# Two-layer hybrid decoder trunk: dilated queries stored by residue, key sums and block choice later, and the next layer's first projections and memory norm inside the end of the MLP

### Which function is being tuned?

```python
h = rms_norm(x, g_mix)
z = h @ w_in                       # q/k/v of 6 dilated heads, of 6 MoBA heads, q of 4 memory heads, 3 gates
gates = sigmoid(z[..., o3:])
o_a = dilated_mixer(rope(q_a) * scale, rope(k_a), v_a)   # (window, dilation) = (128,1), (512,4), (2048,16), 2 heads each
o_b = moba_attn(rope(q_b) * scale, rope(k_b), v_b)       # blocks of 256: own block and the top 3 past ones
o_m = memory_attn(q_m * scale, rms_norm(mem, g_mem), w_mkv)
y = gates[0] * (o_a @ w_pa) + gates[1] * (o_b @ w_pb) + gates[2] * (o_m @ w_pm)
x = x + y @ w_o
x = x + square(relu(rms_norm(x, g_mlp) @ w_up)) @ w_down
```

### Which lines change?

Four parts, all in the order or the layout of the work; no product is added or left out.

1. The queries of units 4 and 5 (d = 4 and 16) are written by residue: the last addition of the rotary embedding, on VectorE for one head and on GpSimd for the other, writes position p of the sequence to column (p mod d) * 2048/d + p div d. The score products then read 128 or 256 adjacent query columns (`qp`) and no longer every d-th one. The keys stay as they were and are read with a stride as stationary operand.
2. In the fills and in unit 0 the sum of a tile's keys (`km`) comes a group of projections later, and in phase 0 the steps of the block choice stand behind five steps of the fill (and the fill starts earlier in the phase) instead of ahead of it.
3. The projections of tiles 0 and 1 for unit 0 of the second layer are taken into the end of the first layer's MLP: from the item (7, 3) on, one step of theirs follows each up and each down tile (20 steps), and what is left of tile 1 comes after the MLP, without a norm beside it. Norms get three steps an up tile in the last group and two a down tile in the last item. For this the MLP's `uT` and `rT` lie in `oT` and not in `set0`, and in that stretch the up tiles use two banks of PSUM and the projections four others.
4. The memory norm of the second layer is queued in the first layer's MLP, from (1, 0) on, and not in the fill of unit 2.

```diff
     return np.ascontiguousarray(t.transpose(2, 1, 0, 3))
 
 
+def residues(row, tt, d):
+
+    return row.rearrange("p (r i) -> p i r", r=d)[:, tt * (512 // d):(tt + 1) * (512 // d), :]
+
+
 class Counts:
 
 
...
 
     steps = []
     bank_left = {}
-    rings = {"S": (0, 1, 2), "O": (3, 4), "P": (5, 6), "G": (7,), "M": (0, 1, 2, 3, 4, 5, 6), "E": (5, 6, 7), "H": (0, 1, 2, 3, 4), "U": (0, 1, 2, 3), "D": (4, 5, 6)}
+    rings = {"S": (0, 1, 2), "O": (3, 4), "P": (5, 6), "G": (7,), "M": (0, 1, 2, 3, 4, 5, 6), "E": (5, 6, 7), "H": (0, 1, 2, 3, 4), "U": (0, 1, 2, 3), "D": (4, 5, 6), "V": (0, 1), "X": (2, 3)}
     bank = {k: Ring(v, bank_left) for k, v in rings.items()}
     left = {k: {} for k in ("pT", "tmpA", "tmpB", "tmpC", "ob", "rc", "nq", "sq", "u", "r", "w")}
     sizes = {"pT": NPT, "tmpA": 2, "tmpB": 2, "tmpC": 2, "ob": 4, "rc": 2, "nq": 3, "sq": 2, "u": 2, "r": 2,}
...
                 bank_left[b] = (("qa", (l, u, hd, tq4)),)
 
     def unit_fill(l, u, wi, qover, vover):
-        pend = None
-        if u == 2:
+        pend = sums = None
+        if u == 2 and l == 0:
 
             for _ in norm_gen("mem", l, 0, 256, l * 3 + 1, (l, "mem"), lambda c: ("memload", l), to="P"):
                 yield 0.5
...
                 if pend is not None:
                     rope_add(pend)
                     yield 1
-                    if u < 3 and pend["which"] == 1:
-                        add("km", l=l, u=u, tt=pend["tt"])
+
+                    if sums is not None:
+                        add("km", l=l, u=u, tt=sums)
+                    sums = pend["tt"] if u < 3 and pend["which"] == 1 else None
                 pend = p
         toks = toks_of(u)
         yield from v_group(l, u, wi, 0, toks, 3, vover)
...
         for hd in range(2):
             if d == 16:
                 for r0 in range(0, 16, 4):
-                    subs = [dict(k=(r0 + j) * 1, st=r0 + j, nq=128, col=128 * j, vi=r0 + j, jk=0, gi=j) for j in range(4)]
+                    subs = [dict(st=r0 + j, qp=(r0 + j) * 128, nq=128, col=128 * j, vi=r0 + j, jk=0, gi=j) for j in range(4)]
                     out.append([dict(br="A", l=l, u=u, hd=hd, d=d, subs=subs, n=512, o={}, ofirst=True, olast=True, r0=r0, before=None)])
                 continue
             for r in range(d):
...
                         subs = []
                         for jk in (j0 + 2 * half, j0 + 2 * half + 1):
                             nq = 256 if jk < nblk - 1 else 128
-                            subs.append(dict(st=jk * 128 * d + r, nq=nq, col=256 * (jk % 2), vi=r * nblk + jk, jk=jk, gi=jk % 4))
+                            subs.append(dict(st=jk * 128 * d + r, qp=(r * nblk + jk) * 128, nq=nq, col=256 * (jk % 2), vi=r * nblk + jk, jk=jk, gi=jk % 4))
                         t = dict(br="A", l=l, u=u, hd=hd, d=d, subs=subs, n=subs[1]["col"] + subs[1]["nq"], o=o, ofirst=half == 0,
                                  olast=half == 1, st0=j0 * 128 * d + r, before=before if half == 0 else None)
                         before = t
...
         if fill is not None:
             fill.rest()
 
+    def first_unit(l, wu, tt, to, tp, qover, vover, beside=2):
+
+        bg_flush(tt)
+        for step in first_groups(l, wu, tt, to, tp, qover, vover):
+            for _ in range(beside):
+                bg_step()
+            yield step
+
+    def first_groups(l, wu, tt, to, tp, qover, vover):
+        pk = yield from qk_group(l, 0, wu, tt, 1, qover, to)
+        pq = yield from qk_group(l, 0, wu, tt, 0, qover, to)
+        rope_add(pk, tp, "tmpC")
+        yield from v_group(l, 0, wu, 4 * tt, toks_of(0), tt, vover, to)
+        rope_add(pq, tp, "tmpC")
+        add("km", l=l, u=0, tt=tt)
+
 
     add("init")
     for _ in range(2):
...
     for l in range(DEPTH):
         hv = (l, "x", 0)
         hm = (l, "x", 1)
-        wu = w_next(l, T_UNIT)
-        prev_end = last.get("down")
+        if l == 0:
+            wu = w_next(l, T_UNIT)
+            add("aug", l=l, which="set0", over=())
 
         freed = {tt: (("h", (hv, tt, 7)),) + ((("xst%d" % tt, l),) if l else ()) for tt in range(NT)}
-        add("aug", l=l, which="set0", over=(prev_end,) if prev_end else ())
         add("aug", l=l, which="mq", over=freed[0])
         add("aug", l=l, which="set1", over=freed[1])
-        qover = (prev_end,) if prev_end else ()
-        vover = (last["pv"],) if l else ()
-
-        def first_unit(tt):
-
-            to, tp = ("M", "M") if tt < 2 else ("P", "S")
-            bg_flush(tt)
-            for step in first_groups(tt, to, tp):
-                bg_step()
-                bg_step()
-                yield step
-
-        def first_groups(tt, to, tp):
-            pk = yield from qk_group(l, 0, wu, tt, 1, qover, to)
-            pq = yield from qk_group(l, 0, wu, tt, 0, qover, to)
-            rope_add(pk, tp, "tmpC")
-            add("km", l=l, u=0, tt=tt)
-            yield from v_group(l, 0, wu, 4 * tt, toks_of(0), tt, vover, to)
-            rope_add(pq, tp, "tmpC")
 
         if l == 0:
             for tt in range(NT):
                 bgq.append((tt, norm_gen("x", 0, tt, 512, 0, hv, lambda c, tt=tt: ("xpart%d" % (4 * tt + c // 2), 0))))
-        now(first_unit(0))
-        now(first_unit(1))
+        if l == 0:
+            fq, fv = (), ()
+            now(first_unit(0, wu, 0, "M", "M", fq, fv))
+            second = first_unit(0, wu, 1, "M", "M", fq, fv)
+        now(second)
         bg_flush(2)
-        attend(tiles_B(l, 0, 0, (0,)) + tiles_B(l, 0, 1, (0,)), Fill(first_unit(2), 24))
-        attend(tiles_B(l, 0, 0, (1,)), Fill(first_unit(3), 24))
+        attend(tiles_B(l, 0, 0, (0,)) + tiles_B(l, 0, 1, (0,)), Fill(first_unit(l, wu, 2, "P", "S", fq, fv), 24))
+        attend(tiles_B(l, 0, 0, (1,)), Fill(first_unit(l, wu, 3, "P", "S", fq, fv), 24))
         bg_flush()
         add("vones", l=l, over=freed[2])
 
...
                 next(put)
                 if u == 0:
 
-                    fill.gen = chain(select_steps(l, 0), fill.gen)
+
+                    fill.gen = chain(islice(fill.gen, 5), select_steps(l, 0), fill.gen)
+                    fill.done = -9
                 attend(tiles, fill, put, (7, 12, 14, 16) if u == 0 else (16, 18, 20, 22))
             else:
                 if ph + 1 < 6:
...
             add("memload", l=l + 1, over=(last["mixp"],))
         prev = None
         wU = wD = None
+        turn_of_layer = None
+        if l + 1 < DEPTH:
+
+            add("aug", l=l + 1, which="set0", over=(wo_end,))
         for item in [(g, tt) for g in range(8) for tt in range(NT)] + [None]:
             if item is not None:
                 g, tt = item
                 if g == 0:
                     bg_flush(tt)
+                if (g, tt) == (1, 0) and l + 1 < DEPTH:
+                    bgq.append(("mem", norm_gen("mem", l + 1, 0, 256, (l + 1) * 3 + 1, (l + 1, "mem"), lambda c: ("memload", l + 1))))
+                if (g, tt) == (7, 3) and l + 1 < DEPTH:
+
+                    wu = w_next(l + 1, T_UNIT, 1)
+                    fq, fv = (wo_end,), (last["pv"],)
+                    second = first_unit(l + 1, wu, 1, "X", "V", fq, fv, 0)
+                    turn_of_layer = chain(first_unit(l + 1, wu, 0, "X", "V", fq, fv, 0), second)
                 if tt == 0:
                     wU = w_next(l, T_MLP + 2 * g)
                 ui, ufree = ring["u"].take()
                 for j in range(4):
-                    b, bfree = bank["U"].take()
+                    b, bfree = bank["V" if turn_of_layer else "U"].take()
                     ri, free = ring["r"].take()
                     s = add("up", l=l, g=g, tt=tt, j=j, wi=wU, bank=b, bfree=bfree, ui=ui, ufree=ufree, ri=ri, free=free, over=wo_end)
                     bank_left[b] = (("relu", s["id"]),)
                     left["r"][ri] = (("u", s["id"]),)
                     w_over(wU, "up", s)
                     bg_step()
+                    if g == 7 and l + 1 < DEPTH:
+
+                        bg_step()
+                        bg_step()
+                    if turn_of_layer:
+                        next(turn_of_layer)
+                if turn_of_layer:
+                    w_issue()
                 cur = (g, tt, ui, s["id"])
             else:
                 cur = None
...
                     left["u"][ui] = (("down", s["id"]),)
                     w_over(wD, "down", s)
                     bg_step()
+                    if turn_of_layer:
+                        next(turn_of_layer)
+                        if tt == 3:
+                            bg_step()
                 if g == 7:
                     at = dict(xat)
                     if l + 1 < DEPTH:
...
         flat0 = set0[:].rearrange("p a t -> p (a t)")
         oflat = oT[:].rearrange("p c t -> p (c t)")
         yT = flat0.rearrange("p (c t) -> p c t", c=8)
-        uT = [flat0[:, i * 2048:(i + 1) * 2048].rearrange("p (j t) -> p j t", j=4) for i in range(2)]
-        rT = [flat0[:, 4096 + i * 512:4096 + (i + 1) * 512] for i in range(2)]
```

(22 more changed lines are left out.)

### What did one profiled run look like?

The page is one execution under the profiler, slowest core; times in us unless marked ns, Lnnn a source line. Parts: engine busy times, 40 slices in busy tenths (PEclk is TensorE's granted clock), DMA queues, the critical chain, the costliest instruction groups (busy, mean ns, idle before and its releaser), DMA issues.

```text
span 2186.3 us, 38005 instructions; the slowest of 8 cores (2173.9 to 2186.3 us)
## 1 busy us (share of the span) xinstructions
PE 2058.5 (94%) x12530; PEld 1045.7 (48%) x12748; DVE 994.3 (45%) x1632; ACT 873.2 (40%) x1578; POOL 666.6 (30%) x587
## 2 busy tenths in 40 slices
PE   5789999999999999999967999989999999999997
PEld 2456666344444444444434566654444444444443
DVE  4634355334435333334565444643353444444447
ACT  5568965423322111111346788662242311111114
POOL 2312232342423333333213123324244233333331
PEclk9899999999999999999989999999999999999998
DMA  8110113643432222222411101155434222222213
GB/s 219 30 29 11 25 20 97 152 86 71 77 81 39 39 39 39 39 40 39 130 62 30 31 17 17 19 173 108 78 70 82 52 39 39 39 39 39 39 20 154
DMA packets 20188, 133.94 MB, mean 61 GB/s; under 512 B 2440, under 2 KB 2568, under 8 KB 12752
## 3 DMA queue, kind: packets, MB, share of 16 engines
q0 software_dynamic: 12816, 85.99, 22.4%
q1 hardware_dynamic: 7184, 45.50, 6.0%
HBM read 200.68 MB, written 16.78 MB: 99 GB/s over the span
## 4 chain that ended last, share of the span: by engine, by line
PE 81%; DVE 6%; issue 5%; POOL 4%; ACT 2%; DMA 2%; SPq 0%; DVEq 0%; ACTq 0%; POOLq 0%
PE ps L1064 20%; PE ps L1073 19%; PE ps L1035 15%; PE ps L1055 5%; PE ps L900 4%; PE ps L1046 4%; PE ps L972 3%; PE ps L929 3%; POOL set L1308 2%; PE ps L1013 2%; DVE tmpB L1181 1%; PE ps L962 1%; PE ps L875 1%; DVE hT L1163 1%; PE ps L911 1%
## 5 line engine op out<-in xcount | busy, mean ns | idle before, releaser
L1267 DVE TENSOR_TENSOR xT_sb<-ps,xT_sb 128x512 f32<-128x512 f32 x576 | 397.0, 691 | 547.8 <-PE ps L1073 427.5
L1073 PE MATMUL ps<-set,wr 128*128 128x512 bf16 x2008 | 455.2, 379 | 3.4 <-DVE xT_sb L1267 1.3
L1064 PE MATMUL ps<-hT,wr 128*128 128x512 bf16 x2006 | 451.2, 379 | 3.5 <-DVE hT L1163 1.3
L1326 POOL TENSOR_TENSOR set<-set 128x512 bf16<-128x512 bf16 x256 | 270.7, 1058 | 599.5 <-ACT set L1150 599.5
L1150 ACT ACTIVATE set<-ps 128x512 bf16<-128x512 f32 x256 | 152.8, 597 | 679.5 <-PE ps L1064 674.4
L1131 ACT ACTIVATE xT_sb<-ps 128x512 bf16<-128x512 f32 (+1 forms) x624 | 327.1, 547 | 191.4 <-PE ps L972 54.6
L1035 PE MATMUL ps<-hT,wr 128*128 128x512 bf16 x1498 | 364.9, 382 | 8.2 <-DVE tmpA L1262 3.4
L1073 PEld LDWEIGHTS ps<-set,wr 128*128 128x128 bf16 x2048 | 200.1, 98 | 244.2 <-issue 5.9
L1064 PEld LDWEIGHTS ps<-hT,wr 128*128 128x128 bf16 x2048 | 200.2, 98 | 243.4 <-issue 2.2
L1035 PEld LDWEIGHTS ps<-hT,wr 128*128 128x128 bf16 x1536 | 151.1, 99 | 189.1 <-issue 10.9
L900 PE MATMUL ps<-hT,wr 128*128 128x512 bf16 x727 | 213.9, 394 | 17.1 <-DVE hT L1163 6.9
(11 more groups left out here) (109 smaller groups left out, 1955.1 us busy)
## 6 DMA issues: line engine op xcount, KB each, us to landing
wr<-wstream POOLq DMA_DIRECT2D x42, 1024.0 KB, 8.0
wr<-wstream POOLq DMA_DIRECT2D x32, 960.0 KB, 7.7
wr<-wstream POOLq DMA_DIRECT2D x11, 768.0 KB, 8.0
xT_sb<-xT SPq DMA_DIRECT2D x16, 512.0 KB, 20.1
xT_sb<-xT SPq DMA_DIRECT2D x4, 2048.0 KB, 12.1
xspill<-xT_sb SPq DMA_DIRECT2D x4, 2048.0 KB, 7.3
xT_sb<-xspill SPq DMA_DIRECT2D x4, 2048.0 KB, 10.1
outT<-xT_sb SPq DMA_DIRECT2D x16, 512.0 KB, 2.9
```

The costliest lines, as they stand in the source:

```text
L1064: m = e.matmul(banks[s["bank"]][:, :], lhsT=wU[:, kc, s["j"] * 128:(s["j"] + 1) * 128], rhs=hT[:, kc, s["tt"] * 512:(s["tt"] + 1) * 512], ...
L1073: m = e.matmul(banks[s["bank"]][:, :], lhsT=wD[:, jj, s["co"] * 128:(s["co"] + 1) * 128], rhs=uT[s["ui"]][:, jj, :], start=jj == 0, stop=j ...
L1267: e.tensor_tensor(out=dst, in0=banks[s["bank"]][:, :], in1=dst, op=ALU.add).then_inc(sem["x"], C.up("x", i))
L1326: e.tensor_tensor(out=uT[s["ui"]][:, s["j"], :], in0=r, in1=r, op=ALU.mult).then_inc(sem["u"], C.up("u", i))
```

### How long did it take before?

| | before |
|---|---|
| time, median of 3 | 2189.61 us (2188.44 to 2337.6) |
| the profiled execution's own time | 2187.91 us |
| its span (slowest core) | 2186.3 us |
| spans of the 8 cores | 2173.9 to 2186.3 us |
| mean granted TensorE clock, die 0 / die 1 | 0.981 / 0.982 |
| PE busy | 2058.5 us (94%) |
| VectorE (DVE) busy | 994.3 us (45%) |
| ScalarE (ACT) busy | 873.2 us (40%) |
| GpSimd (POOL) busy | 666.6 us (30%) |
| chain that ended last | PE 81%, DVE 6%, issue 5%, POOL 4%, ACT 2%, DMA 2% |

### Did it help?

Change in run time: +0.80%.

The kernel after takes 2207.22 us (median of 5, 2205.09 to 2321.75) against 2188.72 us for the kernel before on the same chip: a ratio of 1.0080, with a 95% interval of 1.0066 to 1.0094, so some 17.5 us more (14 to 21). 1% is 21.9 us. The profiled execution after has a span of 2205.7 us (its slowest core is core 2), before 2186.3 us.

The account below looks back on a forecast made before the run. TensorE was taken to bound the kernel nearly everywhere, busy 94% of the span. Gains of 17, 14, 4 and about 2 us sum to 37: 2190 less 37 is 2153; predicted 2152 us, from 2136 to 2170.

Parts of the forecast that it names:

- four gains: Turn of the layer 17 us, dilated scores 14, block choice 4, memory norm out of the fill about 2.
- counter-case: VectorE and two PSUM banks stall the MLP's end, the gap moves, GpSimd's scattered writes delay fills: 2200 us; no separate chance.
- The reads: Dilated scores of units 4 and 5: adjacent query columns make products cheaper, about 18 us, counted as 14.
- The step down to 14: Dilated scores: the strided key loads stay and may hide part of about 18 us, so 14 counted.
- The writes: Last rotary additions of the dilated queries: scattered writes go to engines that have time; no cost in the sum.
- The turn of the layer: Between layers 1 and 2: tiles 0 and 1 taken into the MLP bring back 17 of some 27 us.
- The memory norm out of the fill: Second layer's memory norm, no longer in the fill of unit 2: about 2 us less.
- Key sums and block choice: Fills and block choice: a 4.2 us wait, with a twin expected in the first layer; 4 us counted.
- the one wait named for them: At the turn of the layer, PE waits 4.2 us for a key sum behind GpSimd.

### Why was the prediction wrong?

It forecast 2152 us, 37 us less, from four gains; measured were 17.5 us more. The main cause is twofold. The scattered writes of the dilated queries cost 31.7 us (between the kernel with reads and writes changed and the one with the reads alone), twice what the cheaper reads bring, so that the new layout as a whole cost 16.4 us where 14 were to be won; and the projections and norms taken into the MLP cost 20.6 us where 17 and 2 were to be won. The reordered key sums and block choice, which won 18.0 us alone, hide half of these 37 us. The forecast had a counter-case of 2200 us, in which the gap only moves and the scattered writes on GpSimd delay the fills. Both happened, and the time is above even that one.

**The reads: right.** It took 14 us for score products that no longer read every 4th or 16th query. With only the reads changed (the queries still in the order of the sequence, so that they met the wrong keys) the kernel took 15.3 us less (ratio 0.993, 0.991 to 0.9949), and products of 256 columns fell from 398 to 274 ns, with the keys' stride unchanged. Its sum was slightly off: 48 times 126 ns and 64 times 195 ns are 18.5 us before the sixteen short products of d = 4, not 18 with them. The step down to 14 for the keys' stride was a guess that came out near; no run tests it. The Trainium skill says in "SBUF — State Buffer", section "Door 1: The DMA port swizzle", that accesses want at least two hits in each line of 16 bytes and that crossing to a new one costs. The trace agrees for stride 16 (32 bytes in bf16, 404 ns against 227), and not for stride 4: 8 bytes, two in a line, and the product still took 398 ns against 274; here the measurement decides.

**The writes: the step that failed first.** "The scattered writes go to engines that have time" put them at nothing in the sum; the two engines were busy for 45% and 30% of the whole kernel. But the additions stand in a chain that feeds the fill: the next projection's rotary product waits for the buffer that the addition frees, and PE waits for that product. Where position follows position, each element goes to another residue's region: 4.2 to 4.5 us an addition on GpSimd and not 1.77, 2.5 on VectorE and not 0.69. With the dilated queries' new layout alone, the dilated units of a layer went from 101.2 to 108.9 us; PE idled 13.0 us in them and not 2.7, and its granted clock fell from 1.00 to 0.95. The kernel took 16.4 us more (ratio 1.0075, 1.0051 to 1.0099). Walked residue by residue, with adjacent writes, the same additions took 1.1 us on VectorE and about 3.0 on GpSimd, and the kernel could not be told from the one before (0.9964, 0.9925 to 1.0003). So the order of the walk, not the layout as such, turned the new layout from something neutral into a loss.

**The turn of the layer: the other step that failed.** Of some 27 us of idle and slow time, 17 were to come back. That VectorE sets the pace there was right (it had some 24 norm products between 1080 and 1120 us, not the 16 that the prediction counts), and so was the warning that its work isn't less. The stretch from the last down tile to the first score did shrink, from 31.5 to 6.1 us, but the prediction's own counter-case, that the gap only moves, is what happened, and more. With the projections and the memory norm in the MLP alone the kernel took 20.6 us more (ratio 1.0094, 1.0074 to 1.0114): the MLP grew by 28.6 us, some 12 of it the work moved there (an estimate: with single norm steps it grew by 16.9 us, 5.1 of them waits), and the stretch behind the first score by 15.9. The two PSUM banks of the up tiles, which the counter-case feared, show in no wait. Three things were not priced:

- The norm's steps come in bursts of three behind each up tile. ScalarE takes its steps in the order of the list, so a square issued there stands behind the relu of that very tile, and the statistics product, two squares behind, waits for it in PE's order: 7.0 us. For the residual additions that free its banks PE waits 5.5 us: 2.0 behind norm products in a row, 3.5 behind a key sum that itself waits for GpSimd. With single steps in place of the bursts, and nothing else changed, the loss fell from 20.6 to 7.7 us.
- The memory norm out of the fill was to bring 2 us. It had covered the arrival of the next unit's weights, issued only when a slot came free: PE's wait for them rose from 1.9 to 7.3 us. With that norm back in the fill this wait was gone and the stretch 4.1 us shorter; by the times, 1.0075 (1.0045 to 1.0104) against 1.0094, that is the likely size and not a proven one.
- The last norms, done ahead of the first score before, now end behind it. The first exponential writes where tile 2 of the residual was and waits 8.9 us on ScalarE for that tile's norm products on VectorE; the squares of the last tile stand behind it, and PE waits 6.4 us for them. With single norm steps this wait stayed (6.5 us), and the stretch behind the first score stayed 16.9 us longer than before. This is read from the traces; no run took it away alone.

**Key sums and block choice: right in sign, mis-sized.** It counted 4 us, the one wait named for them; alone it took 18.0 us off (ratio 0.9918, 0.9901 to 0.9936). The named wait fell only from 4.2 to 2.8 us in a layer. The traces put the rest down to VectorE's order: a key sum that waits for GpSimd's 1.77 us addition holds back all that stands behind it in the list. VectorE idled 28.7 us ahead of the 24 key sums before, 0.7 us with them a group later, and PE's waits for rotary products (5.2 and 1.9 us in layer 2) fell to 1.4 and none. In the middle third of the stretch from the first score of layer 2 to the first dilated one, the granted clock was 1.00 and not 0.93. How the 18.0 us divide between the late sums, the late choice and the earlier fill was not tried.

### What carries over to other kernels?

A layout change moves a stride from one engine to another: price the strided side on the engine that gets it, by one instruction and by the chain it stands in, and look for the walk order that keeps the writes adjacent. Where every engine takes its steps in the order of a list, the place of a step can count more than its length: key sums that were ready late, put one group later, freed what waited behind them (18.0 us, together with a later block choice and an earlier fill), and norm steps bunched in threes cost 12.9 us that single ones didn't. And work that seems to be in the way may be covering a transfer or another engine's latency: before it is moved, look at what will wait in its place.

### What was not expected of the hardware?

- An addition of 64 x 512 from fp32 to bf16 took 0.69 us on VectorE with adjacent writes, 2.5 us when every write jumped to another residue (1024 bytes on for d = 4, 256 for d = 16), and 1.1 us with adjacent writes and both inputs read with stride 4 or 16, the same for both strides. On GpSimd the three were 1.77, 4.2 to 4.5 and 2.8 to 3.1 us.
- The moving operand of these score products (bf16, 72 partitions) pays for its stride at 8 bytes already: 398 ns against 274 for 256 columns, with the stationary operand's stride the same.
